# Final norm of each FFN, the second layer's input projection and the output stores moved into the closing block of a two-layer hybrid decoder

### What does this kernel compute?

```python
for layer in range(DEPTH):                       # DEPTH = 2
    xn = rmsnorm(h, norm_g[layer, 0])
    mix = mixer_even(xn, w_in_even, ...) if layer % 2 == 0 else mixer_odd(xn, w_in_odd, ...)
    h = h + rmsnorm(mix, norm_g[layer, 1])
    ff = swiglu(rmsnorm(h, norm_g[layer, 2]), ffn_wg[layer], ffn_wu[layer], ffn_wd[layer])
    h = h + rmsnorm(ff, norm_g[layer, 3])
y_prompt, y_sample = h of the prompt, h of the samples   # each projection is x @ w
```

### What does the change do?

`close_layer` now goes on behind the down projection. The last down tile is computed by halves of the tokens, the first half's squares are summed while the second half is computed, and VectorE and ScalarE normalise half by half, by the same helpers that the norm behind the out projection uses. Squares of the down tiles are taken tile by tile. In layer 0, TensorE computes the first four tiles of the odd input projection chunk by chunk as the halves come; ScalarE casts their weights and GpSimd subtracts for the low parts; the other 20 tiles follow in a loop. In layer 1 the transposes, copies and stores follow in the same block, by blocks of tokens.

```diff
+        n_h, n_l = at("normed_high_a", 11792, [128, KC, HALF], F32R), at("normed_low_a", 14032, [128, KC, HALF], F32R)
+        n_b = at("normed_b", 16272, [128, KC, 2, HALF], F32R)
+        acc_o, sq_o = at("ffn_square_sum", 39232, [128, T]), at("ffn_squares", 39792, [128, T])
+        g_h, g_l = at("next_w_high", 0, [128, 4, 1024], F32R), at("next_w_low", 20752, [128, 4, 1024], F32R)
+        sq_n = [at("next_squares", col, [128, HALF]) for col in (*range(4096, 6056, HALF), 24848)]
+        acc_n = at("next_square_sum", 25128, [128, T])
+        yt = at("tokens_out", 0, [128, 6, D])
...
+                if last_layer:
+                    yp = io["y_prompt"][0]
+                    for b, (t0, n) in enumerate(BLK):
+                        for e in range(2):
+                            sp.wait_ge(y_copied[e], b + 1)
+                        dst = io["y_sample"].rearrange("b t d -> (b t) d") if b == SB else yp[max(t0 - META, 0):t0 + n - META]
+                        sp.dma_start(dst, yt[META if b == 0 else 0:n, b, :]).then_inc(y_stored, 16)
+                    sp.wait_ge(y_stored, 16 * len(BLK))
+                    return
                 for slot in range(2):
                     when_split(31 + slot)
-                    if units[1] is not None:
-                        send(sp, units[1], slot, slot)
+                    send(sp, units[1], slot, slot)
+                for slot in range(2):
+                    sp.wait_ge(next_lo, 2 * slot + 2)
+                    send(sp, units[1], slot, 2 + slot)
+                with sp.Fori(0, 4) as i:
+                    for slot in range(2):
+                        when_split(i * 2 + (33 + slot))
+                        send(sp, units[1], slot, i * 2 + (4 + slot))
+                for slot in range(2):
+                    when_split(41 + slot)
+                    send(sp, units[2], slot, slot)
...
+                def first_tiles(nn, fh, fl, x, parts, ready, hsum):
+
+                    fw = [(chunks(fh[:, t, :]), chunks(fl[:, t, :])) for t in range(4)]
+                    for k in range(KC):
+                        first_products(nn, fw, x, k, 0, range(4))
+                        if k == 1:
+                            pe.wait_ge(*ready)
+                            for i, src in enumerate(parts):
+                                last = mm(banks[3][:, 0:HALF], ones[:, :], src[:, HALVES[1]], start=(i == 0),
+                                          stop=(i == len(parts) - 1))
...
+                down_tile(3, 0)
+                for p in range(2):
+                    pe.wait_ge(w_lo[p], 32)
+                pe.wait_ge(tile_evac[2], 14)
+                down_piece(7, 1, 0, (0,))
+                down_piece(7, 1, 1, (0,)).then_inc(f_half, 1)
+
+                def sum_first_half():
+                    pe.wait_ge(tile_evac[0], 15)
+                    pe.wait_ge(f_acc, 6)
+                    mm(banks[1][:, 0:HALF], ones[:, :], acc_o[:, HALVES[0]], start=True, stop=False)
+                    pe.wait_ge(f_sq, 8)
+                    mm(banks[1][:, 0:HALF], ones[:, :], sq_o[:, HALVES[0]], start=False, stop=True).then_inc(o_sum, 1)
+
+                down_piece(7, 1, 0, (1,), sum_first_half).then_inc(used[0], 1)
+                down_piece(7, 1, 1, (1,)).then_inc(used[1], 1)
+                if last_layer:
+                    pe.wait_ge(f_sq, 9)
+                    for i, src in enumerate((acc_o, sq_o)):
+                        last = mm(banks[3][:, 0:HALF], ones[:, :], src[:, HALVES[1]], start=(i == 0), stop=(i == 1))
+                    last.then_inc(o_sum, 1)
+                    for j, (b, kk) in enumerate(Y_JOBS):
+                        t0, n = BLK[b]
+                        pe.wait_ge(h_done, 16 + KC * (t0 + n > HALF) + kk + 4)
+                        if j >= 4:
+                            pe.wait_ge(y_copied[j % 2], (j - 4) // 2 + 1)
+                        if j == 0:
+                            pe.wait_ge(o_evac_b, 3)
+                        for i in range(4):
+                            last = mm(banks[4 + j % 4][0:n, i * 128:(i + 1) * 128], h[:, kk + i, t0:t0 + n], ident[:, :],
+                                      start=True, stop=True, is_transpose=True)
+                        last.then_inc(y_turned[j % 2], 1)
+                    return
+                first_tiles(1, g_h, g_l, lambda a, k: (n_b[:, k, 0], n_b[:, k, 1]) if a else (n_h[:, k], n_l[:, k]),
+                            (acc_o, sq_o), (f_sq, 9), acc_n)
+                with pe.Fori(1, 6) as i:
...
+                def down_turn(i, slot, first=False):
                     for p in range(2):
                         if p == 0:
                             act.wait_ge(w_full[1 - slot], i * 16 + (W + 32 + 320 + 16 + 16 * slot))
                         act.wait_ge(used[p], i * 2 + (27 + slot))
                         high(w_h[:, p, :], down_raw(1 - slot, p), p)
...
+                    act.wait_ge(tile_evac[2 * slot], i + 12)
+                    if not first:
+                        act.wait_ge(f_acc, i * 2 + (slot - 1))
+                    o_ = out[:, bass.ds(i * 2 + slot, 1), :].rearrange("p a t -> p (a t)")
+                    nc.scalar.activation(acc_o[:, :] if first else sq_o[:, :], o_, ACT.Square).then_inc(f_sq, 1)
...
+                act.wait_ge(f_evac, 1)
+                act.wait_ge(f_acc, 6)
+                nc.scalar.activation(sq_o[:, HALVES[0]], out[:, 7, HALVES[0]], ACT.Square).then_inc(f_sq, 1)
+
+                def next_first(t):
+                    if t % 2 == 0:
+                        act.wait_ge(w_full[t // 2], W_NEXT + 16)
+                    raw = ring[:, t // 2, 0:2048].rearrange("p (k a n) -> p k a n", k=KC, a=2)[:, :, t % 2]
+                    nc.scalar.copy(chunks(g_h[:, t, :]), raw).then_inc(next_hi, 1)
+
+                if not last_layer:
+                    next_first(0)
+                o_root_of(1, 0)
+                if not last_layer:
+                    for t in range(1, 4):
+                        next_first(t)
+                act.wait_ge(used[1], DOWN_END)
+                nc.scalar.activation(sq_o[:, HALVES[1]], banks[5][:, 0:HALF], ACT.Square).then_inc(f_sq, 1)
+                nc.scalar.copy(out[:, 7, HALVES[1]], banks[5][:, 0:HALF]).then_inc(o_evac_b, 1)
+                if last_layer:
+                    o_root_of(1, 1)
...
+                def normalise(nn, pre, x, squares, next_high):
+
+                    for a in range(2):
+                        for k in range(KC):
+                            act.wait_ge(h_done, 16 * nn + KC * a + k + 1)
+                            nc.scalar.mul(x(a, k), h[:, k, HALVES[a]], gain(*pre, k)).then_inc(xh_done, 1)
+                            nc.scalar.activation(squares(a, k), h[:, k, HALVES[a]], ACT.Square).then_inc(h_sq, 1)
+                            if a == 0 and k == 2:
+                                o_root_of(nn, 1)
+                            if a == 1 and k == 2:
+                                h_root_of(nn, 0)
+                            if a == 1 and k in (3, 5):
+                                next_high((k - 3) // 2)
+                    h_root_of(nn, 1)
+
...
+                normalise(1, (layer + 1, 0), lambda a, k: n_b[:, k, 0] if a else n_h[:, k], lambda a, k: sq_n[k][:, :], in_first)
+                with act.Fori(1, 5) as i:
+                    for q in range(4):
+                        in_high(i, q)
+                for q in range(2):
+                    in_high(5, q)
...
+                def normalise(nn, o_, post, pre, x, squares, hsum):
+
+                    for a in range(2):
+                        c = HALVES[a]
+                        dve.wait_ge(o_root, 2 * nn + a + 1)
+                        v.reciprocal(rpost[:, c], rpost[:, c])
+                        if a:
+                            dve.wait_ge(o_evac_b, 2 + nn)
+                        v.drain()
+                        for step in range(KC + (3 if pre else 1)):
+                            k = step
+                            if k < KC:
+                                v.scalar_tensor_tensor(out=o_[:, k, c], in0=o_[:, k, c], scalar=gain(*post, k),
+                                                       in1=rpost[:, c], op0=ALU.mult, op1=ALU.mult).then_inc(y_done, 1)
+                            k = step - 1
+                            if 0 <= k < KC:
+                                dve.wait_ge(y_done, 16 * nn + KC * a + k + 1)
+                                v.tensor_tensor(h[:, k, c], h[:, k, c], o_[:, k, c], ALU.add).then_inc(h_done, 1)
+                            if pre is None:
+                                continue
+                            k = step - 2
+                            if 0 <= k < KC:
+                                dve.wait_ge(xh_done, 16 * nn + KC * a + k + 1)
+                                xh, xl = x(a, k)
+                                v.scalar_tensor_tensor(out=xl, in0=h[:, k, c], scalar=gain(*pre, k), in1=xh.bitcast(F32),
```

(157 more changed lines are left out.)

143 lines of the change are left out of this document (60 added, 83 removed).

### What does the profiler show before the change?

One profiled execution on the slowest core, in us unless ns is written; L12 is line 12 of the kernel. 1 busy time (PEld: TensorE's weight loads), 2 busy tenths in 40 slices (PEclk: granted clock), 3 DMA queues, 4 the chain that ended last, 5 costly groups with the idle time before them and its releaser, 6 DMA issues. The chain is left out here.

```text
span 1896.6 us, 31249 instructions
## 1 busy us (share of the span) xinstructions
PE 1711.6 (90%) x12427; PEld 1553.7 (82%) x12427; DVE 829.7 (44%) x1503; ACT 450.5 (24%) x656; POOL 292.4 (15%) x368
## 2 busy tenths in 40 slices
PE   5999998698887999999999899979579999999995
PEld 4999954465547899999999599956278999999994
DVE  3332544534434753444322633357657543443225
ACT  4111311122213522222111311132334222221111
POOL 1411001001000043333100000030200433331000
PEclk9999987677988999999999999988679999999998
DMA  4222210142874123333332022230131233333311
GB/s 129 89 71 78 67 49 1 51 145 83 273 235 144 34 67 88 88 88 83 106 91 64 33 68 88 88 87 1 50 108 29 67 88 88 88 91 98 91 30 47
DMA packets 225248, 159.70 MB, mean 84 GB/s; under 512 B 18041, under 2 KB 206437, under 8 KB 225048
## 3 DMA queue, kind: packets, MB, share of 16 engines
q1 hardware_dynamic: 220832, 156.40, 28.2%
q0 software_dynamic: 3280, 1.85, 0.5%
q10 hardware_dynamic: 1064, 0.51, 0.1%
HBM read 149.11 MB, written 9.88 MB: 84 GB/s over the span
## 5 line engine op out<-in xcount | busy, mean ns | idle before, releaser
L1883 PE MATMUL psum<-mixed_high,w_high 128*128 128x280 f32 x1472 | 310.5, 292 | 20.7 <-DVE mixed_low L2109 18.7
L1883 PE MATMUL psum<-mixed_high,w_low 128*128 128x280 f32 x1472 | 312.4, 294 | 0.0
L1883 PE MATMUL psum<-mixed_low,w_high 128*128 128x280 f32 x1472 | 309.6, 292 | 0.0
L1994 ACT CAST w_high<-ring 128x1024 fp32r<-128x1024 f32 (+1 forms) x128 | 144.5, 1129 | 659.1 <-PE psum L1883 630.7
L2101 DVE TENSOR_TENSOR w_low<-ring,w_high 128x1024 fp32r<-128x1024 f32 (+1 forms) x128 | 212.7, 1662 | 141.8 <-ACT w_high L1994 141.8
L1883 PEld LDWEIGHTS psum<-mixed_high,w_high 128*128 128x128 f32 x1472 | 235.9, 190 | 21.9 <-DVE w_low L2101 19.6
L1883 PEld LDWEIGHTS psum<-mixed_high,w_low 128*128 128x128 f32 x1472 | 236.4, 190 | 0.0
L1883 PEld LDWEIGHTS psum<-mixed_low,w_high 128*128 128x128 f32 x1472 | 233.9, 189 | 0.0
L348 PE MATMUL psum<-normed_high,w_high 128*128 128x280 f32 x832 | 174.9, 292 | 3.8 <-PEq L531 3.8
L348 PE MATMUL psum<-normed_high,w_low 128*128 128x280 f32 x832 | 176.4, 293 | 0.0
L348 PE MATMUL psum<-normed_low,w_high 128*128 128x280 f32 x832 | 174.5, 291 | 0.0
(11 more groups left out here) (400 smaller groups left out, 2822.3 us busy)
## 6 DMA issues: line engine op xcount, KB each, us to landing
ring<-in_ffn_wd SPq DMA_DIRECT2D x16, 1408.0 KB, 7.0
ring<-in_ffn_wg SPq DMA_DIRECT2D x40, 512.0 KB, 3.9
ring<-in_ffn_wu SPq DMA_DIRECT2D x40, 512.0 KB, 5.1
projected<-in_cache_fox_k SPq DMA_DIRECT2D x64, 256.0 KB, 4.1
ring<-in_w_in_even SPq DMA_DIRECT2D x14, 1024.0 KB, 5.3
ring<-in_w_in_odd SPq DMA_DIRECT2D x12, 1024.0 KB, 5.0
v_pages<-in_cache_fox_v SPq DMA_DIRECT2D x32, 256.0 KB, 3.5
projected<-in_cache_fox_v SPq DMA_DIRECT2D x16, 256.0 KB, 3.1
```

What stands on the lines that cost most here:

```text
L1883: done = mm(banks[2 * tl + a][:, 0:HALF], w, m[a], start=first and s == 0, stop=last and s == 2)
L1994: nc.scalar.copy(dst, src).then_inc(w_hi[p], 1)
```

### How long did it take before?

| | |
|---|---|
| median of 3 runs | 1893.98 us |
| profiled execution: its own time / its span | 1898.12 us / 1896.6 us |
| TensorE busy (matmul) | 1711.6 us, 90% |
| VectorE / ScalarE / GpSimd busy | 829.7 / 450.5 / 292.4 us |
| matmul 128x280 (L1883, three kinds) | 292 to 294 ns each, 158 of them start in 20.00 us |
| high part of a weight piece (L1994, mean) | 1129 ns |
| low part of a weight piece (L2101, mean) | 1662 ns |
| copy of half a down tile out of PSUM (L2207) | 444 ns median |
| one of 16 scale steps of the separate norm (L598, 560 tokens) | 794 ns median |
| reciprocal of half a row in the block's own norm (L2135) | 1900 ns median |

### Faster or slower?

Change in run time: -1.1%.

| | before | after |
|---|---|---|
| median | 1894.8 us (4 runs) | 1872.43 us (4 runs, 1868.77 to 1879.6) |
| ratio to before, 95% interval | | 0.9886 [0.9855, 0.9918] |
| span of the profiled execution | 1896.6 us | 1870.3 us |
| layer 0: copy of the last full down tile to the first rotation matmul | 200.4 us | 188.8 us |
| layer 1: copy of the last full down tile to the end of the span | 54.4 us | 44.4 us |

A forecast was written before the change was run, and what follows sets the result against it. TensorE was taken to bound the kernel, idling in the changed places while VectorE carries a norm. 1894 - 19 (layer 0) - 10 (layer 1) = 1865 us, between 1857 and 1874; faster by over 0.2%: 0.96.

The forecast's parts named there:

- 19 in layer 0: Between down projection and odd input projection: 32 us idle, minus 7, 3.4 and 3 of losses, saves about 19 us.
- 10 in layer 1: Tail after the last down tile: residual complete near 1877 instead of 1885.0, then transposes and barrier; saves 10 us.
- the norm less than forecast: Layer 1 norm: by halves, residual complete some 23 us after the last tile's first half, near 1877.
- the end more: Layer 1, after the complete residual: the end comes about 8.5 us behind it, and a closing barrier adds 1.
- 7 of the 12 groups of transposes: Layer 1 tail: 7 of the 12 transposes remain, so the end comes about 8.5 us behind the residual.
- the list of losses: Layer 0: 7 us for the pattern, 3.4 for the weight split and 3 for GpSimd, off the 32 us.
- put at 3.4 us: Ahead of the halved last down tile: splitting its second weight piece, a cast and a copy or subtraction, some 3.4 us.
- The slowing of VectorE beside GpSimd: Layer 0 norm's first half: may slip 3 us while GpSimd makes four splits of about 2.5 us each.
- the pattern that the block already has behind its out projection: Layer 0 copies it: TensorE fell to 28 and 23 matmuls in 5 us, missing 27 matmuls, 3.5 us.
- the term of 7 us: Layer 0: 3.5 us of missed matmuls, with the squares' sums and the last tile, taken as 7 us lost.
- The rival that did not come: Layer 0 projection: clock granted at 0.8, its 147 us of matmuls take 37 more, 1902 us; slower given 0.02.

### Why the forecast held, and which terms missed

**The main cause.** In the kernel before, TensorE had no projection and no transposes to work on for 32 us between the layers and for 26 us at the end (1859.19 to 1885.33), while VectorE carried the norm behind the down projection. The change fills the first place with the first four tiles of the next input projection and shortens the second by starting the norm half a tile early and with most squares already summed. With the tiles moved behind the norm and all else as changed, the kernel took 1891.87 us, 0.9992 of before, and the stretch from the copy of the last full down tile to the next block's first matmul (a rotation) was 206.4 us, against 188.8 us changed and 200.4 before: the matmuls beside the norm are what pays in layer 0. With the layer 1 part alone the ratio was 0.9939, with the layer 0 part alone 0.9921; each place gave what the whole change shows there. Within layer 1 no run parts the halved tile from the early squares. The traces give the shares: from the full tile's copy to the next copy 17.0 us before and 13.2 after, from there to the complete residual 25.8 and 20.0, from there to the end 11.6 and 11.2; and the reciprocal starts 3.4 us behind that copy, 11.1 before.

**The direction and the range held; the sum was too large.** 29 us were forecast (19 in layer 0, 10 in layer 1, 1865 us), 22 were measured (1872.43 us).

**Layer 1: 10 us forecast, 10.0 measured, by terms that cancel, so the match is luck.** The last down tile is now computed by halves of the tokens, and the stall ahead of it cost more than 3.4 us (13.2 us from the full tile's copy to the first half's, where 8.5 is the undisturbed figure), the norm less than forecast (the residual was complete 20 us behind the first half, not 23), and the end more (11.2 us from there, not 9.5). That 7 of the 12 groups of transposes would remain behind the norm was wrong: 8 did. VectorE copies every other group out and is busy with the norm, so its first copy started at 1859.04, when the norm was done, and TensorE, four groups in, had stood still for 7.44 us, as the fifth group needs the bank that VectorE copies first.

**Layer 0: 19 us forecast, 11.6 measured. The step that failed is the list of losses, 13.4 us: it had stalls in it, and no half pace behind them.**

- The first half of the last down tile waits until both of its weight pieces are split, and this was put at 3.4 us. It was 3.16 us of idle, and then the clock was granted at 0.50: together 6.0 us. With the second piece waited for only where it is used, the clock stayed at 1.00, the 14.5 us from copy to copy became 8.5, and the kernel took 1863.3 us.
- The slowing of VectorE beside GpSimd was put at 3 us, from a row of the kernel before in which VectorE's multiplications of 560 columns took 1.6 us each beside GpSimd's of the same size. Here each operation of VectorE waited for the end of an instruction of GpSimd, and these took 2.4 to 2.6 us each: scale steps of 2.1 us on average instead of 0.50 and an addition of 2.58 us instead of 0.44, so the first residual was complete 6.9 us behind the reciprocal instead of 1.4. With GpSimd making the low part of the first weight alone, which then served all four tiles, the part of the stretch behind the first half's copy was 4.6 us shorter, 2.2 of stall and 2.4 of half pace, so this term was 1.6 us too small.
- The stall of 1.97 us ahead of the second half's products was forecast as part of the pattern that the block already has behind its out projection, where the counterpart of 2.01 us kept its clock in the kernel before; here 5 us ran at 0.69 and 0.62, some 1.7 us lost.
- The step to the next block cost 0.7 us more: TensorE idled 1.88 us ahead of the first rotation matmul, 1.17 before.

These are 2.6 + 1.6 + 1.7 + 0.7 = 6.6 us. Against them stands a gain that the forecast left out as well: the kernel before ran its input projection at half pace behind the 32 us, about 1.7 us lost there, and the changed kernel does not.

```profile
1085.00:1090.00 5.00, 3.62 (x17) 3.63 (x18) 4.19 (x4) 0.88 (x2) 0.00 (x0) 0.70 0.49 159
1090.00:1095.00 5.00, 5.00 (x40) 5.00 (x39) 0.71 (x3) 0.61 (x1) 0.00 (x0) 0.96 0.15 51
```

So 4.9 of the 7.4 us missed are accounted for, and 2.5 stay open. Part of it is likely the term of 7 us for what the pattern itself loses. It was built on two windows of 5 us with 28 and 23 matmuls, but a window also counts those already running: 26 and 21 start there, so against 39 at full pace they miss 31, 4.0 us and not 3.5 (in the same way some 156 and not 158 start in 20.00 us, 128 ns from one to the next); and it leaves out the pattern's last two short stalls (0.59 and 0.98 us in the kernel before, 0.58 and 0.91 us here).

The Trainium skill, "TensorE: Matmul & The Clock Gate", section "What's actually happening", says that the array's clock is gated by how busy it has lately been, and that the moment it switches varies from run to run. The traces agree: in ten stalls of 3.16 us at the same instruction, over six kernels, nine were followed by windows at a lower granted clock and one was not. So the 2.6 and 1.7 us of half pace are what this execution had, not a fixed price.

**GpSimd's part of the change brought no gain.** With the low parts of all four weights made by VectorE, TensorE's first product came 10.7 us behind the first half's copy, and 12.8 us with GpSimd, so 2.1 us are surely the splits'. From that copy on the stretch was 6.1 us shorter; the other 4 us are half pace that did not come in that execution, some 1.7 of them behind a later stall that has nothing to do with GpSimd. The kernel took 1868.98 us. That the whole time is lower is likely, not shown, as the intervals overlap (0.9858 [0.9837, 0.9880] against 0.9886 [0.9855, 0.9918]). The Trainium skill, "GPSIMD Engine Reference", section "4.1 Engine selection", puts elementwise work with two inputs on VectorE, with GpSimd at about half its speed. The trace agrees: 2.49 us against 1.23 us for the same subtraction of 1024 columns, and that leaves out what GpSimd takes from VectorE meanwhile.

**The rival that did not come.** A clock of 0.8 through the longer run of matmuls would have given 1902 us. The granted clock stood at 1.00 from 1085 to 1223.4 us, where the projection ends. The changed kernel's wider spread goes with the clock: the mean granted share of its four executions was 0.930, 0.928, 0.925 and 0.922 at 1868.77, 1871.89, 1872.97 and 1879.6 us. Behind which stalls it was lost stays open: only one execution has a trace.

### What carries over to other kernels?

A norm between two matmul stages is hidden by work that can start on its first chunk; halving and starting early without such work made the stretch 6 us longer here, and would have made it some 4 us shorter, an estimate, without the early wait and GpSimd's hold on VectorE. When counting what is left of a bubble, price a stall of TensorE like those here (2 to 3.4 us) with the half pace that may follow it, up to 2.8 us, and count the half pace that the old bubble had. Wait for each operand only where it is used: a wait put four microseconds too early cost 4.7 and 6.0 us. Handing a two-input operation to GpSimd is not free for VectorE in that same moment: count one whole GpSimd instruction for each two-input operation of VectorE that meets it, and look whether VectorE has time to spare before.

### What did the runs show of the hardware?

- While GpSimd subtracted two tensors in SBUF, VectorE's operations with two SBUF inputs waited for it, one operation for one subtraction: subtractions ended at 1055.87, 1058.43 and 1060.94, operations at 1056.18, 1058.74 and 1061.25 (1.72, 2.64 and 2.58 us long instead of 0.50, 0.50 and 0.44). VectorE's next operation took 0.50 us again. Its reciprocal, one input, took 1.90 us in both cases. The three other traced kernels with all four splits on GpSimd show the same durations within 0.01 us. In the kernel before GpSimd's two squarings (560 columns) ended at 1057.16 and 1058.74 and VectorE's at 1057.76 and 1059.34, 0.60 us later both times: shorter instructions, and a shorter wait. The Trainium skill, "GPSIMD Engine Reference", section "1. Specifications", says that GpSimd's way to SBUF is shared with VectorE and contended by instructions with two SBUF inputs; the trace agrees in which operations are hit, and shows in these three a factor of 3.4 to 5.9.
- The granted clock after equal stalls differed. The 3.16 us stall cost 1.3 to 2.8 us more in nine of ten cases and nothing in one. The stall of 3.37 us beside GpSimd was followed by a lower clock in two kernels and not in the one with the moved wait (1.00 from 1055 to 1060 us). Ahead of the second half's products, a stall of 1.97 us led to 0.69 and 0.62, one of 1.98 us in the kernel with the moved wait to 0.50 and 0.84, and one of 1.96 us in the kernel with VectorE's splits to nothing (1.00 from 1075 to 1087.5 us). The counterpart of 2.01 us in the kernel before led to nothing (1.00 from 650 to 670 us). Behind stalls of 1.20 and 1.23 us in two kernels the clock stayed at 1.00.
